# Eight-core hybrid decoder step on Trainium2: u and v of the first three tiles projected ahead of the adaLN shift, in another order of loads

### What is the reference?

```python
mod = silu(c) @ w_ada + b_ada                      # (B, 6*1024), one row per sequence
sh1, sc1, gt1, sh2, sc2, gt2 = split(mod, 6)
h = rmsnorm(x, g_mix) * (1.0 + sc1) + sh1          # token-mixing sub-layer
u, v, bg, cg, hin = split(h @ w_in, ...)           # 5 x 512 columns
u = gelu(u)
v = rmsnorm_per_head(gelu(v), g_v)
a_out = u * (tril(w_s) @ v + b_s)                  # per chunk of 128, per head
y_conv = short_conv(cg * hin, width 3)
x = x + gt1 * (concat([a_out, bg * y_conv]) @ w_out)
h2 = rmsnorm(x, g_ffn) * (1.0 + sc2) + sh2         # channel-mixing sub-layer
x = x + gt2 * (square(relu(h2 @ w_ff1)) @ w_ff2)
y = rmsnorm(x, g_final)
```

### Which lines change?

- The queue's order becomes ada 2, first half of u's block (k 0 to 3), ada 3, second half of u, v, ada 0, ada 1, C, h, B, ada 4, ada 5. The x rows of tiles 1 and 2 wait for ada 2 and ada 3, w_s for u's second half.
- Tiles 0 and 1 both go through the f32 transposes; u of tiles 0 and 1 is accumulated in two halves of k.
- u of tiles 0 to 2 is copied raw from PSUM to SBUF (in w_out's space) and takes bias and gelu from there; v of tiles 0 and 1 is projected ahead of the shift into PSUM groups left open, which one more matmul closes with the bias.
- After the shift come C of tile 0, spatial mixing, h of tile 0 and so on, in another order; w_out is loaded after its space is free.
- At the turn from A to B, the squares, means and normalised rows of B's first tile come one step earlier, and the first block of w_ff2 is issued a little later.

```diff
-HOLD = {0: (3, 4), 1: (5, 6)}
+U_BANKS = ((3, 4), (0, 1), (3, 4))
+V_BANKS = ((2, 5), (6, 7), (3, 4))
...
     sqv, sqv_off = take("sqv", DA, F32)
     vn, vn_off = many("vn", 2, DA, BF16)
-    xn = [at("xn%d" % i, vn_off + 4096 * i, D, F32) for i in range(2)]
+    xn = [[at("xn%d%d" % (i, j), (vn_off, wout_off)[i] + 4096 * j, D, F32) for j in range(2)] for i in range(2)]
     uT, _ = many("uT", 2, 4 * TILE, BF16)
     Cs, _ = many("Cs", 2, TILE, F32)
     acc, _ = many("acc", 2, TILE, F32)
...
-        def first_transposes():
-            for n, b in enumerate(XT_BANKS):
-                ps, before = banks.fixed(b, hT_dve if n % 2 else hT_act, ("x", n))
-                home["x", n] = ps
-                pe.wait_ge(x_scaled, 1)
+        def first_transposes(i, hf):
+            for n in (2 * hf, 2 * hf + 1):
+                ps, before = banks.fixed(XT_BANKS[n], hT_dve if n % 2 else hT_act, ("x", i, n))
+                home["x", i, n] = ps
+                pe.wait_ge(*before)
+                pe.wait_ge(x_scaled, (i, 1))
                 for kk in range(2):
...
-        def u_held(i):
+        def u_part(i, hf):
             for c in range(4):
                 o = c % 2 * TILE
-                if o == 0:
-                    ps, before = banks.fixed(HOLD[i][c // 2], u_done, (i, c + 1))
-                    pe.wait_ge(*before)
-                home["u", i, c] = ps[:, o:o + TILE]
-                projection(ps, i, "u", c, o).then_inc(*ps_u.up((i, c)))
+                if hf == 0:
+                    if o == 0:
+                        pair, before = banks.fixed(U_BANKS[i][c // 2], ur_done, (i, c // 2))
+                        pe.wait_ge(*before)
+                    home["u", i, c] = pair[:, o:o + TILE]
+                ps = home["u", i, c]
+                pe.wait_ge(win_in["u hi" if hf else "u"], 0)
+                if i < 2:
+                    for n in (2 * hf, 2 * hf + 1):
+                        pe.wait_ge(hT_dve if n % 2 else hT_act, ("x", i, n))
+                else:
+                    h_landed(i)
+                for k in range(4 * hf, 4 * hf + 4):
+                    ins = eng.matmul(ps, lhsT=win["u"][:, k, c * 128:(c + 1) * 128], rhs=a_h3(i)[:, k, :], start=(k == 0 and o == 0), stop=(k == 7 and o > 0),
+                                     skip_group_check=True)
+                if hf and c % 2:
+                    ins.then_inc(*ps_u.up((i, c)))
+
+        def v_open(i, j):
+            ps, before = banks.fixed(V_BANKS[i][j], vg_done, (i, j))
+            home["v", i, j] = ps
+            pe.wait_ge(*before)
+            pe.wait_ge(win_in["v"], 0)
+            h_landed(i)
+            for k in range(8):
+                eng.matmul(ps, lhsT=a_h3(i)[:, k, rows(j)], rhs=win["v"][:, k, :], start=(k == 0), stop=False)
+
+        def v_close(i, j):
+            pe.wait_ge(made, "onesK")
+            pe.wait_ge(bias_done, "v")
+            eng.matmul(home["v", i, j], lhsT=onesK[0:34, :], rhs=vbK[0:34, :], start=False, stop=True).then_inc(*ps_v.up((i, j)))
...
         transposes_of_c()
         banks.ring, banks.i = [0, 1], 0
         ada_cols(2)
-        first_transposes()
+        first_transposes(0, 0)
+        u_part(0, 0)
+        first_transposes(0, 1)
+        first_transposes(1, 0)
         ada_cols(3)
+        u_part(1, 0)
+        first_transposes(1, 1)
+        u_part(0, 1)
+        u_part(1, 1)
         spread_cols(2)
         spread_cols(3)
-        u_held(0)
-        banks.ring, banks.i = [0, 1, 2, 7], 0
-        a_transposes(1, 0)
-        a_transposes(1, 1)
-        u_held(1)
-        ada_cols(0)
         a_transposes(2, 0)
         a_transposes(2, 1)
+        v_open(0, 0)
+        v_open(0, 1)
+        u_part(2, 0)
+        u_part(2, 1)
+        v_open(1, 0)
+        v_open(1, 1)
         spatial_setup()
+        ada_cols(0)
         ada_cols(1)
         bias_cols("u")
-        banks.ring, banks.i = [0, 1, 2, 3, 4, 5, 6], 0
+        bias_row_of_v()
+        v_close(0, 0)
+        v_close(0, 1)
+        v_close(1, 0)
+        v_close(1, 1)
+        v_open(2, 0)
+        v_close(2, 0)
+        v_open(2, 1)
+        v_close(2, 1)
+        banks.ring, banks.i = [0, 1, 2, 5], 0
+        bias_cols("C")
         for c in range(4):
-            u(2, c)
-        bias_row_of_v()
-        v(0, 0)
-        v(0, 1)
-        v(1, 0)
-        v(1, 1)
+            c_of(0, c)
         spatial(0, 0)
         spatial(0, 1)
-        v(2, 0)
-        v(2, 1)
+        banks.ring, banks.i = [1, 2, 5, 0, 6, 3, 4], 0
+        bias_cols("h")
+        for c in range(4):
+            h_of(0, c)
         spatial(1, 0)
         spatial(1, 1)
-        bias_cols("C")
-        bias_cols("h")
-        for c in range(4):
-            ch(0, c)
         bias_cols("B")
-        spatial(2, 0)
-        spatial(2, 1)
         for c in range(4):
             b(0, c)
+        banks.ring, banks.i = [0, 1, 2, 3, 4, 5, 6], 0
         sample_setup()
         ch(1, 0)
         ch(1, 1)
+        spatial(2, 0)
+        spatial(2, 1)
         b(1, 0)
         ch(1, 2)
         b(1, 1)
...
+        def u_raw(i, half):
+            act.wait_ge(ps_u, (i, 2 * half + 1))
+            eng.activation(out=ur[i][:, half * 512:half * 512 + 512], in_=psum[U_BANKS[i][half]], func=AF.Copy).then_inc(*ur_done.up((i, half)))
...
         def u(i, c):
-            ps = home["u", i, c]
-            act.wait_ge(ps_u, (i, c))
+            if i < 3:
+                ps = ur[i][:, c * TILE:(c + 1) * TILE]
+                act.wait_ge(ur_done, (i, c // 2))
+            else:
+                ps = home["u", i, c]
+                act.wait_ge(ps_u, (i, c))
...
+        first_h(1, 0)
+        first_h(1, 1)
+        for half in range(2):
+            u_raw(0, half)
+        for half in range(2):
+            u_raw(1, half)
         spread_rows(2)
         spread_rows(3)
-        a_squares(1, 0)
-        a_squares(1, 1)
-        a_h(1, 0)
-        a_h(1, 1)
         a_squares(2, 0)
         a_squares(2, 1)
         a_h(2, 0)
         a_h(2, 1)
+        for half in range(2):
+            u_raw(2, half)
         spatial_weights(0)
         spatial_weights(1)
         for i in range(3):
-            for c in range(4):
-                u(i, c)
-        for i in range(3):
-            v(i, 0)
-            v(i, 1)
+            for j in range(2):
...
+            else:
+                b_squares(0, 0)
+                b_squares(0, 1)
             ch(i, 0)
             ch(i, 1)
             if i + 1 < NT:
                 a_h(i + 1, 1)
-            else:
-                b_squares(0, 0)
-                b_squares(0, 1)
...
             history(i)
             ch(i, 0)
+            if i + 1 == NT:
+                row_mean("B", 0, 0)
+                row_mean("B", 0, 1)
             ch(i, 1)
             b(i, 0)
+            if i + 1 == NT:
+                b_normed(0, 0)
+                b_normed(0, 1)
             extra(i, 4)
             ch(i, 2)
             b(i, 1)
             if i + 2 < NT:
                 row_mean("A", i + 2, 0)
-            elif i + 1 == NT:
-                row_mean("B", 0, 0)
-                row_mean("B", 0, 1)
             ch(i, 3)
             b(i, 2)
-            if i + 1 == NT:
-                b_normed(0, 0)
-                b_normed(0, 1)
             gated(i, 0)
...
+        def load_u(hf):
+            ks = slice(4 * hf, 4 * hf + 4)
+            eng.dma_start(out=win["u"][:, ks, :], in_=win_src[:, ks, 0:512]).then_inc(*win_in["u hi" if hf else "u"].up(0, 16))
...
         ada(2)
         ident(identf, "identf")
+        load_u(0)
         ada(3)
-        load_win("u")
-        ada(0)
+        load_u(1)
         eng.memset(mhalf, -0.5).then_inc(*made.up("mhalf"))
         ident(identb, "identb")
+        load_win("v")
+        ada(0)
         eng.memset(z3[:, :, 0:2], 0.0).then_inc(*made.up("z0"))
         eng.memset(ones, 1.0).then_inc(*made.up("ones"))
         eng.memset(onesK[0:34, :], 1.0).then_inc(*made.up("onesK"))
         eng.memset(shT, 0.0).then_inc(*made.up("shT"))
         row_rs("A", 0, 0)
         row_rs("A", 0, 1)
-        ada(1)
-        for nm in "vChB":
-            load_win(nm)
         eng.memset(ind2[0:2, :], 1.0).then_inc(*made.up("ind2 ones"))
         pool.wait_ge(made, "ind2 ones")
         eng.affine_select(out=ind2[0:2, :], in_=ind2[0:2, :], compare_op=ALU.is_ge, fill=0.0, base=0, pattern=[[1, 128]],
                           channel_multiplier=64).then_inc(*made.up("ind2"))
...
-            row_rs("A", i, 1)
+        row_rs("A", 1, 0)
+        row_rs("A", 1, 1)
+        ada(1)
+        load_win("C")
+        row_rs("A", 2, 0)
+        row_rs("A", 2, 1)
+        load_win("h")
+        load_win("B")
         pool.wait_ge(wst_in, 0)
         eng.affine_select(out=wst, in_=wst, compare_op=ALU.is_ge, fill=0.0, base=0, pattern=[[0, 8], [-1, 128]],
                           channel_multiplier=1).then_inc(*made.up("tril"))
+        ada(4)
         ada(5)
+        for i in range(3):
+            v_rs(i, 0)
```

(142 more changed lines are left out.)

29 lines of the change are left out of this document (10 added, 19 removed).

### What does the profiler show before the change?

The page is one execution under the profiler, slowest core; times in us unless marked ns, Lnnn a source line. Parts: engine busy times, 40 slices in busy tenths (PEclk is TensorE's granted clock), DMA queues, the critical chain, the costliest instruction groups (busy, mean ns, idle before and its releaser), DMA issues.

```text
span 773.2 us, 15893 instructions; the slowest of 8 cores (767.7 to 773.2 us)
## 1 busy us (share of the span) xinstructions
PE 718.0 (93%) x5732; PEld 494.4 (64%) x5767; DVE 372.9 (48%) x804; ACT 262.9 (34%) x562; POOL 142.9 (18%) x154
## 2 busy tenths in 40 slices
PE   1469999999999998999999999999999999999996
PEld 0355577757576775764784784774874865855854
DVE  0232767776757655550553444434533543533523
ACT  3134235333334342441441350450440530531611
POOL 3231402645363352310010000000000000000000
PEclk9778999999999997999999999999999999999999
DMA  8999998967889658950211301202203201201001
GB/s 168 201 153 160 211 193 116 170 136 191 156 176 158 141 94 128 179 94 1 71 41 36 105 3 54 82 2 56 82 1 55 83 1 56 84 14 41 29 1 55
DMA packets 56034, 73.02 MB, mean 94 GB/s; under 512 B 14468, under 2 KB 43910, under 8 KB 55958
## 3 DMA queue, kind: packets, MB, share of 16 engines
q0 software_dynamic: 32304, 36.70, 33.6%
q1 hardware_dynamic: 23654, 35.30, 14.7%
HBM read 90.72 MB, written 14.86 MB: 137 GB/s over the span
## 4 chain that ended last, share of the span: by engine, by line
PE 82%; DVE 5%; DMA 5%; issue 3%; ACT 3%; POOL 1%; DVEq 0%; ACTq 0%; POOLq 0%
PE ps L675 29%; PE ps L683 25%; PE ps L425 10%; PE ps L520 7%; DMA win_u<-w_in 5%; PE ps L707 4%; PE ps L450 2%; DVE acc L1085 1%; ACT hb L846 1%; PE ps L620 1%; DVE hb L1085 1%; PE ps L366 1%; DVE z L1085 1%; PE ps L398 1%; ACT Cs L937 1%
## 5 line engine op out<-in xcount | busy, mean ns | idle before, releaser
L675 PE MATMUL ps<-hT,wff 128*128 128x256 bf16 (+1 forms) x2048 | 230.1, 275 | 1.7 <-DVE tmpy L1082 1.7
L675 PEld LDWEIGHTS ps<-hT,wff 128*128 128x128 bf16 x2048 | 200.5, 98 | 30.2 <-issue 2.2
L683 PE MATMUL ps<-wff,f1T 128*128 128x512 bf16 (+1 forms) x908 | 192.4, 372 | 1.0
L1703 POOL TENSOR_TENSOR stat<-stat,mhalf 128x1 f32<-128x1 f32 (+1 forms) x64 | 57.3, 895 | 542.2 <-DVE stat L1088 542.2
L957 ACT ACTIVATE rr<-ps,bF 128x256 f32<-128x256 f32 x256 | 117.8, 472 | 113.8 <-PE ps L675 65.0
L683 PEld LDWEIGHTS ps<-wff,f1T 128*128 128x128 bf16 x928 | 90.8, 98 | 101.4
L1082 DVE TENSOR_TENSOR f1T<-rr 128x256 bf16<-128x256 f32 x256 | 106.8, 425 | 78.1 <-ACT rr L957 76.8
L1082 DVE TENSOR_TENSOR tmpy<-ps,gt1B 128x512 f32<-128x512 f32 (+1 forms) x33 | 22.3, 675 | 129.6 <-PE ps L683 109.8
L968 ACT ACTIVATE tmpA<-X 128x1024 f32<-128x1024 f32 x14 | 14.8, 1057 | 153.5 <-DVE X L1082 153.5
L1725 POOL TENSOR_TENSOR X<-tmpx,X 128x512 f32<-128x512 f32 x32 | 41.9, 1319 | 22.6 <-DVE tmpx L1082 22.5
L1085 DVE SCALAR_TENSOR_TENSOR hb<-X,stat,g1B 128x1024 bf16<-128x1024 f32 x30 | 40.7, 1372 | 3.3 <-POOL stat L1703 3.3
(11 more groups left out here) (189 smaller groups left out, 624.7 us busy)
## 6 DMA issues: line engine op xcount, KB each, us to landing
wff<-w_ff POOLq DMA_DIRECT2D x16, 1024.0 KB, 17.7
ada<-w_ada POOLq DMA_DIRECT2D x12, 1024.0 KB, 22.2
X<-x_p SPq DMA_DIRECT2D x16, 512.0 KB, 12.3
y_p<-X SPq DMA_DIRECT2D x14, 512.0 KB, 2.9
x_scr<-X SPq DMA_DIRECT2D x12, 512.0 KB, 5.8
X<-x_scr SPq DMA_DIRECT2D x12, 512.0 KB, 4.0
wout<-w_out POOLq DMA_DIRECT2D x2, 1024.0 KB, 56.4
win_u<-w_in POOLq DMA_DIRECT2D x1, 1024.0 KB, 37.5
```

Source lines behind the costliest of these rows:

```text
L675: ins = eng.matmul(ps[:, 0:w], lhsT=wff1[p][:, k, o:o + 128], rhs=h[:, k, 0:w], start=(k == 0), stop=(k == 7))
L683: ins = eng.matmul(ps[:, 0:w], lhsT=f1T[:, k, rows(j)], rhs=wff2[:, k, lo:lo + w], start=(k == 0), stop=(k == 31))
L1703: return eng.tensor_tensor(out=out, in0=in_, in1=mhalf[:, 0:n], op=ALU.pow)
```

### How fast was the old version?

| what | before |
|---|---|
| time, median of 3 runs | 777.7 us (776.2 to 778.31) |
| time of the profiled execution | 774.7 us |
| its span, slowest core (core 6) | 773.2 us; all cores 767.7 to 773.2 |
| TensorE matmul busy | 718.0 us, 93% |
| VectorE, ScalarE, GpSimd busy | 372.9, 262.9, 142.9 us |
| mean granted clock of TensorE, core 6 | 0.972; dies 0.992 and 0.992 |

### What was predicted before the run?

The prediction took the start, to about 90 us, as bound by the weight queue and then the shift. About 9.5 us there plus 3 us at the turn made 12.5 us, less 3 us for new waits: 768 us, range 763 to 775.

### Did it help?

The kernel now needs 0.58% more time.

The changed kernel is slower: 780.5 us (median of 16 runs) against 775.7 us, ratio 1.0058, 95% interval 1.0042 to 1.0074, that is 4.5 us. A few executions of either kernel were disturbed and are left out of the ratios.

A forecast was written before the change was run, and what follows sets the result against it.

The forecast's parts named there:

- the sum for the start: Start of the kernel, up to about 90 us: 13.7 us moved less some 4 us of delay, net about 9.5 us won.
- the credit of 13.7 us for moved matmuls: Stretch after the shift: u of tile 2 (6.39 us) and v of tiles 0 and 1 (7.3 us) leave it.
- the 4 us for a later shift: Weight queue: v's block ahead of ada 0 and ada 1 delays the shift by 7.4 us, some 4 us net.
- The half of the 7.4 us for v's block: Weight queue: holding back the x rows and w_s gives back half of the 7.4 us delay of the shift.
- taken off 3 us: New waits, 3 us: tile 2's transposes stand ahead of v on TensorE, and later weights are wanted sooner.
- The turn to part B: Turn from A to B: squaring earlier hides most of TensorE's 3.8 us wait for normalised rows, say 3 us.
- The way to the other side: Queue to about 130 us: lead becomes waits for B, w_out, ada 6, shift 7 us later; about 781 us; slower 0.09.

### Why was the prediction wrong?

I forecast 768 us and the change measured 780.5 against 775.7, ratio 1.0058 (1.0042 to 1.0074). That it came out slower, and not even, is one line: behind B of tile 0 the change starts the ring of PSUM banks (the list from which the kernel hands out banks in turn) anew at bank 0. Without that line the changed kernel took 0.9992 of the time before (0.9978 to 1.0006), so the restart costs some 5.1 us. That it would have been even, and not 9.5 us faster, is the sum for the start: the credit of 13.7 us for moved matmuls and the 4 us for a later shift were both wrong.

- **The restart, which the prediction did not see.** In the change tile 0's B columns sit in banks 2, 5, 0 and 6, and the restart hands the sample's first transpose bank 0, the third column's, though VectorE had emptied banks 3, 4 and 1 by 107.8 us on core 5, before B's matmuls were done (108.4). TensorE takes its work in order, so it stood 4.68 us until VectorE had emptied bank 0 at 112.8 us, and with it stood C and h of tile 1. Its granted clock was then 0.66 in the mean from 110 to 120 us: C's first eight matmuls took 1.91 us, at the lower of the two levels (1.2 GHz), instead of 1.04. With the ring kept they began 3.7 us behind the first B matmul instead of 8.8 and ran at the full clock (1.00). The Trainium skill (Perfetto Trace Analysis, section Matmuls) says that independent groups should rotate through different PSUM banks so that emptying one overlaps the next; the trace agrees, with 4.68 us where the rotation was broken and no wait before the transpose where it was kept. The Trainium skill (TensorE: Matmul & The Clock Gate, section HAM oscillation — how this bites in real kernels) tells of a matmul kernel in which a wait ahead of each group of matmuls let the clock drop, so that the group behind it started slow; the 1.91 us columns behind the wait bear that out.
- **The credit of 13.7 us for matmuls moved ahead of the shift (u of tile 2, v of tiles 0 and 1): the term that carried the sum, and it was wrong.** The prediction counted every moved microsecond in full, as if TensorE, 92% busy from 60 to 130 us on core 6, held the stretch. With 9.5 us of just these matmuls left out of the kernel before, in place, the time fell by 1.7 us only (0.9978, 0.9959 to 0.9997). On core 5 the time from ScalarE's first gelu of v of tile 0 to v of tile 3 on TensorE, which ends the reordered part, was 57.6 us without them and 57.85 with them: behind the first v the chain of waits goes through gelus, means, products and small transfers on ScalarE, VectorE and GpSimd (70 to 75.5 us on core 5), and TensorE's busy time was filling, not holding. The 6.39 us for u of tile 2 was a half-clock row besides; on core 5 the same 32 matmuls took 3.65 us.
- **The delay of the shift, put at 4 us: mis-sized.** u's bias, the first work that needs the shift, ran at 59.44 us on core 5 before and at 73.86 after, 14.4 us later (mean of the cores 60.5 and 72.2). Of that, 9.8 us are the later landing of ada 1, the shift's second block (issued at 18.3 us and landed 35.9 us later before, 30.6 and 33.4 us after, so 54.2 and 64.0 us). The half of the 7.4 us for v's block that the x rows and w_s held back were to give back does not show. The rest is TensorE's order: when ada 1 was there, u of tile 2 was under way, and the shift's columns stood behind it, v of tile 1 and the w_s transposes until 70.78 us. Tile 2's transposes had held the queue before, with waits of 4.5 and 1.7 us, for which, together with the later weights, the prediction had taken off 3 us. With v's block alone moved ahead of ada 0 and ada 1 in the kernel before, the time grew by 0.54% (0.34 to 0.73), so lateness here is paid.
- **The turn to part B, put at 3 us: right, and sized too small.** Alone it took the kernel to 0.9908 (0.9875 to 0.9941); in the traces the way from v of tile 3 to part B is 4.7 us shorter on core 5, and the 3.8 us wait is gone in the change too.
- **The way to the other side** was nearly hit in its time (781 us), by luck, for its waits did not come: no wait for B, w_out or ada 6 shows in the changed kernel.

The account goes by means over the cores, and against the old kernel with the new turn alone, whose start is the old one. u's bias ran at 62.6 us there and at 71.7 in the change with the ring kept, 9.1 us later; from it to v of tile 3 it took 67.3 us there and 63.2 with the ring kept. So the shift's delay cost 9.1 us instead of 4, all that was moved brought 4.1 us instead of 13.7, and the start lost 5.0 us (v of tile 3 at 129.9 and 134.9 us) instead of winning 9.5. The restart puts v of tile 3 at 138.9 us, 4.0 more (3.6 of it behind the start of B of tile 0), and 4.7 come back at the turn, which leaves 4.3; measured are 4.5. The start in the profile before was 2.5 us earlier than the 129.9 us used here, but that profile was early: over 32 executions of the kernel before a core's span was 771.7 us in the mean, of which 642.0 lie behind v of tile 3, and that gives 129.7.

What stays open: what in the order behind the shift keeps the rest of the credit, and how the later load and TensorE's own order share the delay. In the changed kernel, putting the shift, the first gelu of v or the first product of u and the mixed v earlier gave 1.0063, 1.0039 (1.0075 without the earlier load of the shift) and 1.0078, the last two of these together 1.0014. All of these kernels still had the restart, so that wait blurs what they say; they were not tried with the ring kept.

### What carries over to other kernels?

When a change reorders work that shares a ring of PSUM banks, write down for the first taker behind it which engine empties its bank and when: a restart at bank 0 looks neutral and cost about as much here as the turn gained. A stretch in which TensorE is 92% busy can still be held by a chain over other engines; leaving the matmuls out in place is a quick test of what moving them can bring. And work put "ahead" of an event in an in-order queue is ahead of it only while the event is late for its own reasons: when the shift's load had come at 64 us, that work itself kept the shift's columns waiting until 70.8 us.

### What did the runs show of the hardware?

A wait of 4.4 to 4.8 us on TensorE was followed by 256-column matmuls at about half rate for some 2 to 6 us, in every kernel with that wait, and with the wait gone the same matmuls ran at the full clock (eight in 1.04 us instead of 1.91). Matmuls taken out of the old kernel made some of those left slower in the same way: on core 5 v's bias row of eight matmuls took 3.39 us instead of 1.9, at a granted clock of 0.57 from 66 to 70 us, and that may have eaten part of the little that was won. I had counted neither.
